# A decoder trunk on one core: the first row tile takes each weight piece by piece, the last row tile's norm goes by column halves, and the first loads are smaller with one gain vector alone in front

## What was changed

It has six edits.

- *First loads.* SP's queue now brings x's first two row tiles by column halves, and unit 0 by halves of two row pieces, in the order x first half, unit 0 first half, unit 0 second half, x second half, unit 1, x's other row tiles. The first norm's gain is loaded alone; the other seven vectors go behind the positions on ScalarE's queue in layer 0. In both layers only the gain is transposed at the start, and the other vectors at the boundary between the two halves of the first column block, from where ScalarE copies them in three pieces.
- *First low part.* In layer 0 VectorE subtracts the first half of unit 0, and GpSimd the second half after it.
- *Transposes that nobody reads.* TensorE does 12 transposes of the identity into bank 7 when the identity is made, and 7 more after the first transposes of x.
- *Unit 10.* VectorE makes the low part of its first half and GpSimd that of its second half after it; TensorE goes over all four row tiles with the first two row pieces, and then again with the other two.
- *Row GEMMs.* For the first row tile of each unit (in the mixer's output from the second unit on), TensorE goes over the row pieces outside and the column halves inside, and asks for the unit's second half only where it comes to it.
- *The last row tile* of the last layer: squares, gain, update and store go by column halves, and the mean and the refinement are put together from the two sums.

```diff
+        def load_first_gain(eng, l):
+
+            eng.dma_start(vec_a[0:8, :], norm_mix_pre[l].rearrange("(k p) -> k p", p=P)).then_inc(gain_vec_landed.sem, 16)
+
+        def load_vecs(eng, l):
+
+            for g, vec in enumerate((norm_x_pre, norm_mem, norm_ffn_pre)):
+                eng.dma_start(vec_b[8 * g:8 * g + 8, :], vec[l].rearrange("(k p) -> k p", p=P)).then_inc(vecs_landed.sem, 16)
+            for g, vec in enumerate((cmp_pe_k, cmp_pe_v)):
+                eng.dma_start(vec_a[32 + 16 * g:48 + 16 * g, :], vec[l].rearrange("(q a) d -> q (a d)", a=2)).then_inc(vecs_landed.sem, 16)
+            eng.dma_start(vec_b[24:90, :], ffn_conv_w[l].rearrange("w (f p) -> (w f) p", p=P)).then_inc(vecs_landed.sem, 16)
+            eng.dma_start(vec_b[90:112, :], ffn_conv_b[l].rearrange("(f p) -> f p", p=P)).then_inc(vecs_landed.sem, 16)
...
-            sp.dma_start(h[:, 0:2], x_tiles[:, 0:2]).then_inc(pro_x, 16)
-            sp.wait_ge(pro_pool, 1)
-            load_vecs(sp, 0, False, True)
-            for u in range(2):
-                sp.dma_start(shape_unit(raw[:, u % RING, :], u), unit_source(0, u)).then_inc(raw_landed[u % RING], 16)
+            sp.dma_start(h[:, 0:2, 0:512], x_tiles[:, 0:2, 0:512]).then_inc(pro_x, 16)
+            sp.dma_start(shape_unit(raw[:, 0, :], 0)[:, 0:2], unit_source(0, 0)[:, 0:2]).then_inc(pro_raw, 16)
+            sp.dma_start(shape_unit(raw[:, 0, :], 0)[:, 2:4], unit_source(0, 0)[:, 2:4]).then_inc(raw_landed[0], 16)
+            sp.dma_start(h[:, 0:2, 512:D], x_tiles[:, 0:2, 512:D]).then_inc(pro_x1, 16)
+            sp.dma_start(shape_unit(raw[:, 1, :], 1), unit_source(0, 1)).then_inc(raw_landed[1], 16)
             sp.dma_start(h[:, 2:4], x_tiles[:, 2:4]).then_inc(pro_x2, 16)
...
-            for t in range(T):
+            for t in range(T - 1):
                 sp.wait_ge(h_done.sem, h_done.at(DEPTH, t - T + 1))
                 sp.dma_start(out[0, P * t:P * t + P, :], h[:, t, :]).then_inc(stored, 16)
-            sp.wait_ge(stored, 16 * T)
+            for n in range(2):
+                if n == 0:
+                    sp.wait_ge(tail_h, 1)
+                else:
+                    sp.wait_ge(h_done.sem, h_done.at(DEPTH, 0))
+                sp.dma_start(out[0, P * T - P:P * T, 512 * n:512 * n + 512], h[:, T - 1, 512 * n:512 * n + 512]).then_inc(stored, 16)
+            sp.wait_ge(stored, 16 * (T + 1))
...
+                    if l == 0 and u == 0:
+                        pool.wait_ge(pro_low, 1)
+                        low_half(0, 1, 2)
+                        continue
+                    if u == in_unit(4, 1):
+                        pool.wait_ge(first_low.sem, first_low.at(l, 1))
+                        low_half(u, 1, 2)
+                        continue
...
-            load_vecs(act, 0, True, False)
+            load_first_gain(act, 0)
             act.dma_start(pos_i[:, 0:4], positions.rearrange("b (t p) -> p (b t)", p=P), allow_slow_non_contiguous=True).then_inc(pro_pos, 16)
             act.wait_ge(pro_dve, 1)
             act.dma_start(pos_i[0:NCMP, 4:5],
                           positions[:, 16:S].rearrange("b (j c) -> (b j) c", c=16)[:, 15:16], allow_slow_non_contiguous=True).then_inc(pro_pos, 16)
+            load_vecs(act, 0)
...
-                for i, n in enumerate((64, 88)):
-                    act.wait_ge(vecs_T.sem, vecs_T.at(l, i + 1))
-                    inc(act.activation(vecs[:, 64 * i:64 * i + n], bank(i, n), ACT.Copy), vecs_ready)
-                act.wait_ge(vecs_ready.sem, vecs_ready.at(l, 2))
+                act.wait_ge(vecs_T.sem, vecs_T.at(l, 1))
+                inc(act.activation(vecs[:, 0:8], bank(0, 8), ACT.Copy), vecs_ready)
+                act.wait_ge(vecs_ready.sem, vecs_ready.at(l, 1))
...
                 hi_pieces(0, range(2))
                 if l == 0:
-                    cast_halves(1)
+                    cast_halves(2)
                 hi_pieces(0, range(2, 4))
                 if l:
                     post_sum(2, 3, l - 1)
-                else:
-                    cast_halves(2)
                 hi_pieces(0, range(4, 6))
                 cast_halves(3)
                 hi_pieces(0, range(6, KD))
                 cast_to(3 if l else 2)
+                act.wait_ge(vecs_T.sem, vecs_T.at(l, 2))
+                act.activation(vecs[:, 8:32], bank(2, 24), ACT.Copy)
+                act.activation(vecs[:, 32:64], bank(2, 32, P), ACT.Copy)
+                inc(act.activation(vecs[:, 64:152], bank(2, 88, 24), ACT.Copy), vecs_ready)
                 hi_pieces(0, range(KD, 2 * KD))
+                act.wait_ge(vecs_ready.sem, vecs_ready.at(l, 2))
                 cast_to(4)
...
-                    post_sum(2, 3)
+                    act.wait_ge(tail_psum, 1)
+                    act.activation(rows[:, 3, 0:512], bank(6), ACT.Square, accum_out=sums[:, 34:35]).then_inc(tail_sums, 1)
+                    wait_out(act, l, 2, 3)
+                    act.activation(rows[:, 3, 512:D], bank(7), ACT.Square, accum_out=sums[:, 35:36]).then_inc(tail_sums, 1)
+                    act.wait_ge(tail_sums, 2)
+                    act.wait_ge(tail_bias, 1)
+                    link(act.activation(est[:, 35:36], sums[:, 35:36], ACT.Ln, scale=1.0 / D, bias=est[:, 36:37]))
+                    inc(act.activation(est[:, 35:36], est[:, 35:36], ACT.Exp, scale=-0.5), post_est)
...
-                dve.wait_ge(vecs_ready.sem, vecs_ready.at(l, 2))
-                lo_pieces(0, range(KD))
+                dve.wait_ge(vecs_ready.sem, vecs_ready.at(l, 1))
+                lo_pieces(0, range(2))
+                if l == 0:
+                    dve.wait_ge(hi_made.sem, hi_made.at(0, 1))
+                    dve.tensor_tensor(lo_half(0, 0), raw_half(0, 0), hi_half(0, 0).bitcast(F32), ALU.subtract).then_inc(pro_low, 1)
+                lo_pieces(0, range(2, KD))
...
+                    if c == 4:
+                        u = in_unit(4, 1)
+                        dve.wait_ge(hi_made.sem, hi_made.at(l, 2 * u + 1))
+                        inc(dve.tensor_tensor(lo_half(u, 0), raw_half(u, 0), hi_half(u, 0).bitcast(F32), ALU.subtract), first_low)
...
-                for t in range(T if l == DEPTH - 1 else T - 1):
+                for t in range(T - 1):
                     add_post(2, t, gain_row_ffn)
+                if l == DEPTH - 1:
+                    dve.wait_ge(tail_sums, 1)
+                    dve.tensor_scalar(est[:, 36:37], sums[:, 34:35], 1.0 / D, EPS, ALU.mult, ALU.add).then_inc(tail_bias, 1)
+                    dve.tensor_scalar(est[:, 37:38], sums[:, 34:35], -0.5 / D, -0.5 * EPS, ALU.mult, ALU.add)
+                    link(dve.tensor_tensor(bank(6), bank(6), gain_row_ffn[:, 0:512], ALU.mult))
+                    dve.wait_ge(tail_sums, 2)
+                    link(dve.tensor_tensor(bank(7), bank(7), gain_row_ffn[:, 512:D], ALU.mult))
+                    dve.wait_ge(post_est.sem, post_est.at(l, 3 * T))
+                    e, y = est[:, 35:36], rstd[:, 35:36]
+                    link(dve.tensor_scalar(sums[:, 35:36], sums[:, 35:36], -0.5 / D, est[:, 37:38], ALU.mult, ALU.add))
+                    link(dve.tensor_scalar(y, e, e, sums[:, 35:36], ALU.mult, ALU.mult))
+                    link(dve.tensor_scalar(y, y, 1.5, e, ALU.add, ALU.mult))
+                    dve.scalar_tensor_tensor(h[:, 3, 0:512], bank(6), y, h[:, 3, 0:512], ALU.mult, ALU.add).then_inc(tail_h, 1)
+                    inc(dve.scalar_tensor_tensor(h[:, 3, 512:D], bank(7), y, h[:, 3, 512:D], ALU.mult, ALU.add), h_done)
...
+            def warm(n):
+
+                for _ in range(n):
+                    pe.transpose(bank(7, P), ident[:], ident[:])
+
+            pe.wait_ge(pro_pool, 5)
+            warm(12)
...
+                    def first_part(i):
+
+                        hi, lo = unit(first + i)
+                        pieces = down_pieces(i) if post == 2 else [2 * i, 2 * i + 1]
+                        st = slice(0, P)
+                        for k in range(len(pieces)):
+                            part_hi, part_lo = down_parts(pieces[k]) if post == 2 else (v[:, pieces[k]:pieces[k] + 1, :] for v in (a_hi, a_lo))
+                            for n in range(2):
+                                if k + n == 1 and (k == 1 or len(pieces) == 1):
+                                    rest(first + i)
+                                nn = slice(512 * n, 512 * n + 512)
+                                if bank_free:
+                                    bank_free(i, n)
+                                ins = three(bank(n), part_hi[:, 0, st], part_lo[:, 0, st], hi[:, k, nn], lo[:, k, nn],
+                                            i == 0 and k == 0, i == n_units - 1 and k == len(pieces) - 1)
+                        return ins
+
                     a, b = n_units - 2, n_units - 1
                     order = [(i, t) for i in range(n_units) for t in range(T)]
                     if post:
```

(49 more changed lines are left out.)

37 lines of the change are left out of this document (17 added, 20 removed).

## The computation

```python
def rms_norm(x, g):
    y = x * lax.rsqrt(jnp.mean(x * x, axis=-1, keepdims=True) + EPS)
    return y * g
...
for l in range(DEPTH):
    a = rms_norm(h, norm_mix_pre[l])
    mix = hybrid_mixer(a, positions, w_in[l], w_out[l], cmp_pe_k[l], cmp_pe_v[l], ...)
    h = h + rms_norm(mix, norm_mix_post[l])
    a = rms_norm(h, norm_x_pre[l])
    m = rms_norm(mem, norm_mem[l])
    h = h + rms_norm(cross_attention(a, m, x_wq[l], x_wk[l], x_wv[l], x_wo[l]), norm_x_post[l])
    a = rms_norm(h, norm_ffn_pre[l])
    h = h + rms_norm(conv_ffn(a, ffn_w_up[l], ffn_conv_w[l], ffn_conv_b[l], ffn_w_down[l]), norm_ffn_post[l])
```

## The kernel as it stood

| what | value |
|---|---|
| median of 3 runs (lowest, highest) | 1725.78 us (1724.88, 1725.81) |
| the profiled execution's own time | 1725.7 us |
| its span | 1724.0 us |
| instructions | 22915 |
| TensorE busy | 1684.9 us, 98% of the span |
| ScalarE, VectorE, GpSimd busy | 41%, 38%, 48% |
| data moved | 154.13 MB, mean 89 GB/s |

### One profiled run, no edit

One profiled execution on the slowest core, in us unless ns is written; L12 is line 12 of the kernel. 1 busy time (PEld: TensorE's weight loads), 2 busy tenths in 40 slices (PEclk: granted clock), 3 DMA queues, 4 the chain that ended last, 5 costly groups with the idle time before them and its releaser, 6 DMA issues.

```text
span 1724.0 us, 22915 instructions
## 1 busy us (share of the span) xinstructions
PE 1684.9 (98%) x9102; PEld 1360.7 (79%) x9102; DVE 648.1 (38%) x1406; ACT 712.3 (41%) x1361; POOL 826.2 (48%) x521
## 2 busy tenths in 40 slices
PE   7999999999999999999999999999999999999997
PEld 5888766887788888888878887768877888888886
DVE  2354666152253223311243456653331622232113
ACT  5425777262362222232353267764432622222222
POOL 5356678354134444455524567664633334443552
PEclk9999999999999999999999999999999999999999
DMA  5324111142122323232322340112421223332321
GB/s 194 102 79 146 50 26 50 62 158 99 37 74 98 98 98 98 74 108 93 119 98 89 99 136 26 26 50 86 159 73 62 76 96 98 98 98 74 109 93 66
DMA packets 100757, 154.13 MB, mean 89 GB/s; under 512 B 4348, under 2 KB 76332, under 8 KB 100652
## 3 DMA queue, kind: packets, MB, share of 16 engines
q1 hardware_dynamic: 97532, 147.15, 26.2%
q10 hardware_dynamic: 3120, 5.52, 1.0%
HBM read 150.56 MB, written 2.10 MB: 89 GB/s over the span
## 4 chain that ended last, share of the span: by engine, by line
PE 91%; POOL 3%; DVE 2%; ACT 2%; issue 1%; DMA 0%; POOLq 0%; SPq 0%; ACTq 0%; DVEq 0%
PE banks L1554 25%; PE banks L1556 24%; PE banks L1555 24%; PE banks L1790 4%; PE banks L1819 4%; PE banks L1843 4%; POOL w_lo L754 2%; PE banks L1981 1%; PE banks L1963 1%; PE banks L1634 1%; ACT w_hi L872 1%; PE banks L1584 1%; DVE banks L1236 1%; DVE h L1237 0%; PE banks L1839 0%
## 5 line engine op out<-in xcount | busy, mean ns | idle before, releaser
L754 POOL TENSOR_TENSOR w_lo<-raw,w_hi 128x1024 fp32r<-128x1024 f32 (+2 forms) x264 | 633.5, 2420 | 766.0 <-ACT w_hi L872 766.0
L872 ACT ACTIVATE w_hi<-raw 128x1024 fp32r<-128x1024 f32 (+2 forms) x264 | 259.5, 1027 | 734.1 <-PE banks L1556 720.5
L1554 PE MATMUL banks<-w_hi,a_lo 128*128 128x512 f32 (+1 forms) x864 | 333.4, 386 | 5.8 <-POOL w_lo L754 5.7
L1556 PE MATMUL banks<-w_hi,a_hi 128*128 128x512 f32 (+1 forms) x864 | 330.1, 382 | 0.0
L1555 PE MATMUL banks<-w_lo,a_hi 128*128 128x512 f32 (+1 forms) x864 | 330.1, 382 | 0.0
L1554 PE MATMUL banks<-a_hi,w_lo 128*128 128x512 f32 x768 | 299.5, 390 | 0.0
L1556 PE MATMUL banks<-a_hi,w_hi 128*128 128x512 f32 x768 | 298.8, 389 | 0.0
L1555 PE MATMUL banks<-a_lo,w_hi 128*128 128x512 f32 x768 | 298.8, 389 | 0.0
L1554 PEld LDWEIGHTS banks<-w_hi,a_lo 128*128 128x128 f32 x864 | 162.2, 188 | 41.6 <-POOL w_lo L754 9.2
L1556 PEld LDWEIGHTS banks<-w_hi,a_hi 128*128 128x128 f32 x864 | 162.2, 188 | 31.6
L1555 PEld LDWEIGHTS banks<-w_lo,a_hi 128*128 128x128 f32 x864 | 162.3, 188 | 31.0 <-issue 0.5
(11 more groups left out here) (231 smaller groups left out, 2337.6 us busy)
## 6 DMA issues: line engine op xcount, KB each, us to landing
raw<-in_ffn_w_up SPq DMA_DIRECT2D x44, 1024.0 KB, 5.1
raw<-in_w_in SPq DMA_DIRECT2D x20, 1024.0 KB, 5.1
raw<-in_ffn_w_down SPq DMA_DIRECT2D x20, 1024.0 KB, 4.9
raw<-in_x_wk SPq DMA_DIRECT2D x8, 1024.0 KB, 5.2
raw<-in_x_wv SPq DMA_DIRECT2D x8, 1024.0 KB, 4.8
raw<-in_x_wq SPq DMA_DIRECT2D x8, 1024.0 KB, 5.1
raw<-in_x_wo SPq DMA_DIRECT2D x8, 1024.0 KB, 5.0
raw<-in_cmp_wk SPq DMA_DIRECT2D x4, 1024.0 KB, 5.4
```

The lines of the kernel that those rows point to most:

```text
L754: inc(pool.tensor_tensor(lo_half(u, half), raw_half(u, half), hi_half(u, half).bitcast(F32), ALU.subtract), lo_made)
L872: inc(act.activation(hi_half(u, half), raw_half(u, half), ACT.Copy), hi_made)
L1554: pe.matmul(dst, st_lo, mv_hi, start=first, stop=False)
L1556: return pe.matmul(dst, st_hi, mv_hi, start=False, stop=last)
```

## On the chip

New time over old: 0.9921, so faster.

The changed kernel took 1711.89 us (median of 4 runs, 1711.55 to 1712.49) beside 1725.80 for the kernel before (1724.88 to 1726.02): ratio 0.9921 [0.9904, 0.9938], 13.9 us less, where 15.45 were forecast.

What follows compares the result with a forecast made beforehand. TensorE, busy 98% of the span, was taken as the bound, leaving only its waits and the ends: -4.15 (start) - 4.1 (unit 10) - 5.3 (row GEMMs) - 1.9 (tail) = -15.45, from 1725.7 to 1710.2 us; range 1707.8 to 1715.2.

Steps and rivals of the forecast that it cites:

- Unit 10: Input projection, column block 4, second half: both TensorE waits for low parts go, 2.04 us a layer, -4.1 in all.
- The collision: Rival at unit 10: VectorE's half collides with GpSimd, 3.27 us instead of 1.23, part worth about 0; 1714.3 us, chance 0.05.
- Row GEMMs: Three GEMMs a layer: asking later for the second weight half removes six waits of 0.89 us, -5.3 in all.
- The slower rival: Reordered products: each group of three pays 0.11 us for changing banks, 19.4 us in all; 1729.6 us, chance 0.03.
- Tail: After the last product: norm and store by column halves shorten the end by 1.9 us, bounds 1.3 and 2.4.
- The start: Layer 0's start: earlier, faster first products give 5.1 us, less 0.55 at the half boundary: 4.55.
- I take the higher level from the first product: Layer 0's start: unread transposes raise TensorE's clock beforehand, so products run at 0.23 us instead of 0.43.
- the landings: Layer 0's start: x's second column half lands near 9.6 us and the second weight near 12.3.
- The weak start: Rival: lower clock or loads landing together, start yields 3.2 us or 1; 1712.1 to 1714.3 us, chance 0.17.
- Layer 1's start: Layer 1's start with its half boundary: 0.55 us lost at the boundary, 0.15 gained before it, 0.40 lost together.
- one copy fewer: Layer 1's start: ScalarE makes one small vector copy fewer there, giving 0.15 us.
- new waits: Rival: TensorE arrives earlier and finds the next weight late; 4.7 us comes back, 1714.9 us, chance 0.09.

Runs made afterwards that it cites:

- experiment 6: Changed kernel with unit 10 as before (GpSimd makes both halves, TensorE goes row tile by row tile): 1716.25 us, ratio 0.9946.
- experiment 9: Changed kernel keeping unit 10's new product order, but with GpSimd making both halves of the low part: 1714.47 us, ratio 0.9938.
- experiment 5: Changed kernel with the first row tile of the six row GEMMs as before: 1718.19 us, ratio 0.9958.
- experiment 7: Changed kernel with the last row tile's norm as one chain over 1024 columns and its store in one piece: 1714.37 us, ratio 0.9935.
- experiment 2: Changed kernel with twenty unread transposes in place of seven after the first x transposes: 1711.25 us, ratio 0.9917.
- experiment 3: Changed kernel with the seven other vector loads moved from ScalarE's queue to behind x's second half on SP's: 1711.60 us, ratio 0.9919.
- experiment 4: Changed kernel with both twenty unread transposes in place of seven and the vector loads behind x: 1710.38 us, ratio 0.9912.
- experiment 10: Changed kernel with two of ScalarE's four row pieces ahead of the first cross-attention query weight's split: 1711.33 us, ratio 0.9919.
- experiment 11: Kernel before, with two of ScalarE's row pieces put ahead of the query weight's split: 1725.52 us, ratio 1.0002.
- experiment 8: Changed kernel with only its new start; unit 10, row GEMMs and tail as before: 1724.17 us, ratio 0.9993.
- experiment 1: Changed kernel without the nineteen unread transposes of the start (12 + 7): 1712.23 us, ratio 0.9923.
- experiment 12: Changed kernel with twenty unread transposes, vectors behind x, and two row pieces ahead of the query weight's split: 1710.30 us, ratio 0.9914.

## Afterwards

### Why the prediction was right, and where it was off

The forecast was 1710.2 us; 1711.89 lies in its range and in its own narrower one. That narrower one, 1708.5 to 1712.5, is said to follow from the bounds, but the parts' bounds added up give 1708.4 to 1716.7, so its upper end is tighter than its own working. Of 15.45 us the profiled execution gave 13.3: the start fell short by 1.19, the `xv` eviction took 1.09 and layer 1's start 0.27 more than forecast, and the rest gave some 0.4 more. Three of its four parts came out as sized:

- **Unit 10:** 2.09 and 2.08 a layer for 2.04. Experiments 6 and 9 show the two halves of it, as the prediction split them. The collision didn't come, since GpSimd waits for VectorE: 1.23 us.
- **Row GEMMs:** 0.90 to 0.96 for 0.89. That a wait costs some 0.25 us more than its row held; experiment 5 shows the six gaps again. The slower rival, a price on changing banks, is refuted: nothing is missing from the gain.
- **Tail:** 1.9 for 1.9, undone in full by experiment 7.
- **The start:** 3.36 for 4.55 with the half boundary, the term that was mis-sized. Two steps of it failed. "I take the higher level from the first product" held for three products; then the clock fell until about 14.6 (granted 0.51). Executions without the fall (experiments 2 and 6) have 0.7 us more. And the landings, forecast near 9.6 and 12.3, came at 10.3 and 13.0; experiment 3 moves the vectors away and gets an earlier first product, by 0.5 us there. Experiment 4, with the one met and the other nearly, reaches 4.64. The weak start's 3.2, for the lower level throughout, stands ahead of the half boundary, where 3.94 was measured: what came lies between the two.
- **Layer 1's start:** 0.67 lost for 0.40. The half boundary took its 0.57; the 0.15 that one copy fewer was to give at the layer's start didn't come, and 0.10 was lost there. Why was not tried.
- **What no term held:** 1.09 us at the `xv` eviction. The prediction dismissed new waits because the timeline shows weights ready ahead elsewhere, and didn't ask by how much. A query weight that landed 1.3 us later cost 1.09 here, so the margin was some 0.2 us. The other executions with this order of ScalarE's work agree: the lead lost is the load's time less 5.3 us, within 0.05 (nothing at 5.31, 0.36 at 5.70, 1.06 at 6.36, 1.42 at 6.73, 1.69 at 7.00). Experiments 10 and 11 show the mechanism, and that it wasn't there before.

Why that one load is late was not tried, but the traces show what goes with it. It took 6.4 to 7.0 us in eight of the twelve profiled executions with the new start (the changed kernel and experiments 3 and 5 to 10), 5.7 and 5.8 in two (experiments 2 and 1), and 5.1 to 5.3 in experiments 4 and 12 and with the old start. In each of the eight, a packet of 16 KB on a queue that the profile calls "instruction" (q8) begins 1.0 to 1.1 us after the load's issue and takes 1.9 to 2.3 us. The two have none there, but a packet of 8 KB on another such queue (q14) at 2.1 us that takes 1.0. The four short ones have neither in the first 4.8 us. Here are the queues in the first 4.7 us of the load (packets, MB, share of the 16 DMA engines' time), in the changed kernel and then in experiment 4:

```profile
q1 hardware_dynamic: 988, 1.00, 61.5%
q8 instruction: 1, 0.02, 2.7%
q14 instruction: 1, 0.01, 1.5%
```

```profile
q1 hardware_dynamic: 1033, 1.04, 65.7%
```

Elsewhere the two go together as well. The fourteen traces hold 1986 weight loads of 1 MB behind the start, with a median of 5.05 us. Of the 93 beside which a q8 packet begins 0.9 to 3 us after the issue, 54 took 6 us or more; of the 1737 without one in the first 4.5 us, 61 did, most of them loads of the mixer's output weights at the same places in every trace, for which no cause is shown. In the kernel before, the q8 packet nearest to the query weight came 5.55 us after its issue, when it had landed; in the changed kernel it came at 1.06. No run moved such a packet by itself, and what sets its moment is open, so that it is the cause is likely, not shown.

### What to carry to other kernels

On TensorE here, busy for 98% of the span, a wait was worth the whole gap between the starts around it, some 0.25 us more than its row; it could be taken away by asking later (other work first) or by having another engine make the first half, and the two added. Before counting a gain in an early stage, look for the later place with the least margin: the start's 3.36 us lost a third of itself at one eviction that stood behind an unrelated load in ScalarE's order of work. And a start that is brought forward should keep TensorE busy up to the first product, or part of the time saved may be spent at half clock.

### What the runs showed of the hardware

- The clock can fall while TensorE is already at full work again: the wait was from 8.2 to 10.4 us, and the granted clock was 0.51 from 11.3 to 14.7, in which TensorE was busy throughout. And it is not the length of the wait alone: 1.94 us brought the fall here, 2.72 none in experiment 6. The Trainium skill (TensorE: Matmul & The Clock Gate, Part 1) says that recent activity sets the level and that the moment of a change varies from run to run; the executions with nearly the same start fit both: six of the eight that waited 1.9 us or more fell and none of the three that waited 1.3 us or less, and the fall was over at moments between 13.17 and 14.72 us.
- Transposes alone can raise the clock: in the changed kernel only transposes, 30 of them, ran before the first product at 10.56 us, and the first products started 0.32 and 0.24 us apart; without 19 of them (experiment 1) they started 0.58 and 0.43 apart.
- The granted clock reads 1.00 in a program's first slow stretch (experiment 1, 0.42 us a product), so that the pace must be read too.
- Loads of 1 MB from one queue don't all take the same time: the median was 5.05 us, and 120 of 1986 took 6 us or more, 54 of them with a 16 KB packet of the queue "instruction" beside them. All 15 with such a packet of 1.9 us or longer took 6.2 us or more.
